# Merge stage fed from SBUF for the last head, last recurrence segments between merge steps, and two-bank tanh in a hybrid block

## The diff under test

The gate matmuls of a segment go to pairs of PSUM banks, and one tanh reads both banks (1024 columns); a window has two gate steps instead of four. The merge loads seven heads of RB from DRAM and takes the eighth from GTL in SBUF, with a wait on the segment's result; the last head's results are not stored. VectorE's segments 62 and 63 stand between the merge steps 0 to 10. Weights and rows for the merge are loaded in another order, the x rows are asked for four steps later, and the second row of gate constants (`gate_row(1)`) is written at step 16 of the merge; buffers are laid out anew.

```diff
--- before.py
+++ after.py
@@ -98,7 +98,8 @@
 
-    ps = [nc.alloc_psum_tensor(f"ps{i}", [128, 512], F32) for i in range(8)]
+    ps2 = [nc.alloc_psum_tensor(f"ps{i}", [128, 2, 512], F32) for i in range(4)]
+    ps = [ps2[i // 2][:, i % 2, :] for i in range(8)]
 
@@ -715,7 +716,8 @@
     al = Alloc(DYN)
-    WR = al("WR", [128, 8, 1024], BF16)
+    RB = [al(f"RB{i}", [128, 7, 512], BF16) for i in range(2)]
+    al.off = DYN + 16384
     WF = al("WF", [128, 4, 1024], BF16)
@@ -744,7 +746,7 @@
     LAST_BESIDE = ("cv cv gf gr gf gr cv cv gf gr gf gr", "gf gr gf gr gf gr gf gr", "md zy zy zy zy", "zy zy zy zy")
-    SPLIT = (3, 5)
+    SPLIT = 3
     unit_no, unit_evicted, unit_list = {}, [], {}
@@ -831,53 +833,46 @@
 
-        def gate_step(n):
-            h, di, d, oi, hf = segment(n // 2)
+        def gate_step(g):
+            h, di, d, oi, hf = segment(g)
             gs = slice((d * 8 + h) * 128, (d * 8 + h + 1) * 128)
-            c0 = hf * TH + (n % 2) * TW
             q.wait_ge("l_ub", 4 * h + conv_order(h).index(hf) + 1)
-            b = 2 * (n % 2)
-            q.wait_ge("l_tanh", 2 * (n - 2) + 1)
-            e.matmul(ps[b][:], lhsT=GA[:, gs], rhs=LUB[:, c0:c0 + TW], start=True, stop=True).then_inc(*inc("l_gmm"))
-            q.wait_ge("l_tanh", 2 * (n - 2) + 2)
-            e.matmul(ps[b + 1][:], lhsT=GX[:, gs], rhs=LUB[:, c0:c0 + TW], start=True, stop=True).then_inc(*inc("l_gmm"))
+            for x, weights in enumerate((GA, GX)):
+                q.wait_ge("l_tanh", 2 * (g - 1) + x + 1)
+                for i in range(2):
+                    c0 = hf * TH + i * TW
+                    ins = e.matmul(ps2[x][:, i, :], lhsT=weights[:, gs], rhs=LUB[:, c0:c0 + TW], start=True, stop=True)
+                ins.then_inc(*inc("l_gmm"))
 
...
             units = unit_list[w]
-            gate_step(4 * w)
-            gate_step(4 * w + 1)
-            for unit in units[:SPLIT[0]]:
+            gate_step(2 * w)
+            for unit in units[:SPLIT]:
                 beside(*unit)
-            gate_step(4 * w + 2)
-            for unit in units[SPLIT[0]:SPLIT[1]]:
+            gate_step(2 * w + 1)
+            for unit in units[SPLIT:]:
                 beside(*unit)
-            gate_step(4 * w + 3)
-            for unit in units[SPLIT[1]:]:
-                beside(*unit)
 
...
 
-        def tanh_step(n):
-            g = n // 2
+        def tanh_step(g):
             h, di, d, oi, hf = segment(g)
             r_, i_, a_ = LSET[g % 3]
-            b = 2 * (n % 2)
-            ts_ = slice((n % 2) * TW, (n % 2 + 1) * TW)
             q.wait_ge("l_h", g - 2)
...
                 q.wait_ge("y_st", 64)
-            q.wait_ge("l_gmm", 2 * n + 1)
-            e.activation(out=r_[:, ts_], in_=ps[b][:], func=AF.Tanh, bias=gab[:, d, h:h + 1], scale=0.5).then_inc(*inc("l_tanh"))
-            q.wait_ge("l_gmm", 2 * n + 2)
-            e.activation(out=i_[:, ts_], in_=ps[b + 1][:], func=AF.Tanh, bias=gxb[:, d, h:h + 1], scale=0.5).then_inc(*inc("l_tanh"))
+            for x, (dst, bias) in enumerate(((r_, gab), (i_, gxb))):
+                q.wait_ge("l_gmm", 2 * g + x + 1)
+                e.activation(out=dst[:].rearrange("p (i c) -> p i c", i=2), in_=ps2[x][:], func=AF.Tanh, bias=bias[:, d, h:h + 1],
+                             scale=0.5).then_inc(*inc("l_tanh"))
 
...
             r_, i_, a_ = LSET[g % 3]
-            q.wait_ge("l_tanh", 4 * g + 4)
+            q.wait_ge("l_tanh", 2 * g + 2)
             e.activation(out=a_[:], in_=r_[:], func=AF.Exp, bias=cnegh[:, d, h:h + 1], scale=cnegh[:, d, h:h + 1]).then_inc(*inc("l_exp"))
@@ -909,23 +904,18 @@
             units = unit_list[w]
-            tanh_step(4 * w)
-            tanh_step(4 * w + 1)
+            tanh_step(2 * w)
             decay(2 * w)
...
                 decay_square(2 * w)
-            for kind, head, k, u in units[:SPLIT[0]]:
+            for kind, head, k, u in units[:SPLIT]:
                 if kind in ("gf", "gr"):
                     gate(kind, head, k, u)
-            tanh_step(4 * w + 2)
-            for kind, head, k, u in units[SPLIT[0]:SPLIT[1]]:
-                if kind in ("gf", "gr"):
-                    gate(kind, head, k, u)
-            tanh_step(4 * w + 3)
+            tanh_step(2 * w + 1)
             decay(2 * w + 1)
...
                 decay_square(2 * w + 1)
-            for kind, head, k, u in units[SPLIT[1]:]:
+            for kind, head, k, u in units[SPLIT:]:
                 if kind in ("gf", "gr"):
@@ -1019,30 +1009,39 @@
             keep(*unit)
-        for w in range(33):
-            units = [u for u in unit_list[w] if u[0] in ("cv", "zx", "md")] if w < 32 else []
+        for w in range(32):
+            units = [u for u in unit_list[w] if u[0] in ("cv", "zx", "md")]
             if w > 0:
...
                 keep(*unit)
-            if w < 32 and not on_act(2 * w):
+            if not on_act(2 * w):
                 square(2 * w)
...
                 drive(2 * w - 1)
-                if w == 32:
-                    dve_merge(q, 0)
                 scan(2 * w - 1)
-                if w == 32:
-                    dve_merge(q, 1)
             for unit in units[2:]:
                 keep(*unit)
-            if w < 32 and not on_act(2 * w + 1):
+            if not on_act(2 * w + 1):
                 square(2 * w + 1)
...
                 both(2 * w - 1)
-        dve_merge(q, 2)
+        for t in range(NSTEP + 10):
+            dve_merge(q, t)
+            if t == 0:
+                drive(62)
+            if t == 2:
+                scan(62)
+            if t == 4:
+                both(62)
+            if t == 6:
+                drive(63)
+            if t == 8:
+                scan(63)
+            if t == 10:
+                both(63)
 
@@ -1057,7 +1056,7 @@
             if h > 0:
-                q.wait_ge("l_gmm", 4 * (8 * (h - 1) + 4 + pos) + 4)
+                q.wait_ge("l_gmm", 2 * (8 * (h - 1) + 4 + pos) + 2)
             e.tensor_copy(out=LUB[:, hf * TH:(hf + 1) * TH], in_=LU[:, hf * TH:(hf + 1) * TH]).then_inc(*inc("l_ub"))
@@ -1153,17 +1152,6 @@
                 sp_result(q, h - 1, 3)
-            if w == 31:
-                computed(q, "zy", 7, 3)
-                q.wait_ge("cv_w3", 160)
-                q.wait_ge("y_st", 64)
-                e.dma_start(out=WF[:], in_=wf_s).then_inc(*inc("wf_in", 16))
-                e.dma_start(out=YB[0][:], in_=y_s[0]).then_inc(*inc("yb0", 16))
-                for m in range(4):
-                    e.dma_start(out=WR[:, 2 * m:2 * m + 2, :], in_=wr_s[:, 2 * m:2 * m + 2, :]).then_inc(*inc(f"wr_in{m}", 16))
-                q.wait_ge("l_gc", 2)
-                for i in range(2):
-                    e.dma_start(out=row_s[i].rearrange("(j p) -> p j", p=128), in_=GC[:, i, :], allow_slow_non_contiguous=True).then_inc(*inc("row_st", 16))
             if p == 3 and h < 7:
@@ -1173,21 +1161,24 @@
     h2_end = al.off
-    RB = [al(f"RB{i}", [128, 8, 512], BF16) for i in range(2)]
-    WO = al("WO", [128, 8, 1024], BF16)
-    MG = [Alloc(ga_off)("MG0", [128, 8, 512], BF16), al("MG1", [128, 8, 512], BF16)]
+    WR = al("WR", [128, 8, 1024], BF16)
+    HAL = al("HAL", [128, 8, 64], BF16)
+    assert al.off <= lru_off
+    al.off = lru_off
+    XQ = [al(f"XQ{i}", [128, D], F32) for i in range(4)]
+    WO = [al("WO0", [128, 4, 1024], BF16)]
+    XQ += [al(f"XQ{4 + i}", [128, D], F32) for i in range(2)]
+    XSB = [al("XSB1", [128, D], F32)]
+    WO.append(al("WO1", [128, 4, 1024], BF16))
     GT = [al(f"GT{i}", [128, 512], F32) for i in range(2)]
-    XSB = [al("XSB0", [128, D], F32)]
-    XQ = [al(f"XQ{i}", [128, D], F32) for i in range(6)]
-    XSB.append(al("XSB1", [128, D], F32))
-    HAL = al("HAL", [128, 8, 64], BF16)
-    assert al.off <= gr_off
+    JUNKB = al("JUNKB", [128, D], BF16)
     al.off = gr_off
...
     GG += [Alloc(row_off + 4096 * i)(f"GG{2 + i}", [128, 2, 512], F32) for i in range(2)]
-    JUNKB = al("JUNKB", [128, D], BF16)
+    MG = [Alloc(ga_off)("MG0", [128, 8, 512], BF16), al("MG1", [128, 8, 512], BF16)]
     al.off = y_off + 9088
     HST = [al(f"HST{i}", [128, 8, 4, 128], BF16) for i in range(2)]
+    XSB = [al("XSB0", [128, D], F32)] + XSB
     x_q = x_d.rearrange("(q p) d -> q p d", p=128)
@@ -1204,16 +1195,12 @@
         def rows_r(blk):
-            if blk == 0:
-                computed(q, "cv", 7, 7)
-                evicted(q, "zx", 7, 7)
-                computed(q, "gf", 7, 7)
-                computed(q, "gr", 7, 7)
-            for i in range(4):
-                q.wait_ge(f"rst{i}", 16 * (8 if i <= blk // 2 else 7))
-            if blk >= 2:
+            if blk < 2:
+                for i in range(4):
+                    q.wait_ge(f"rst{i}", 16 * 7)
+            else:
                 q.wait_ge("b_mm", 16 * (blk - 1))
-            e.dma_start(out=RB[blk % 2][:], in_=r_s.rearrange("h p (b c) -> b p h c", c=512)[blk]).then_inc(*inc(f"rb{blk % 2}", 16))
```

(79 more changed lines are left out.)

## What the kernel has to compute

```python
def lru_coeffs(u, ga_w, ga_b, gx_w, gx_b, lam):          # 8 heads of 128 channels
    r = sigmoid(einsum("bnhi,hij->bnhj", uh, ga_w) + ga_b)
    i = sigmoid(einsum("bnhi,hij->bnhj", uh, gx_w) + gx_b)
    log_a = -LRU_C * r * softplus(-lam)
    a = exp(log_a)
    mult = sqrt(maximum(-expm1(2.0 * log_a), 1e-12))
    return a, mult * (i * u)

def merge_mixers(z_f, z_y, z_g, lru_h, w_f, w_r, w_o):    # lru_h = forward scan + backward scan
    f = fourier_mix(z_f) @ w_f
    r = (lru_h * gelu(z_y)) @ w_r
    g_f, g_r = split(sigmoid(z_g), 2, axis=-1)
    return (g_f * f + g_r * r) @ w_o

# block: projections, Fourier mix, recurrence, then
x = x + g1 * merge_mixers(z_f, z_y, z_g, hf + hb, w_fourier, w_lru_out, w_o)
x = x + g2 * conv_ffn(modulate(x, norm2_g, sh2, sc2), rows, ffn_w_up, ffn_conv_w, ffn_conv_b, ffn_w_down)
return rms_norm(x, final_g)
```

## The kernel as it stood

| | before |
|---|---|
| times of 3 runs | 2502.63 us median, 2496.58 to 2714.88 us |
| profiled execution: time, span of the slowest core | 2502.3 us, 2500.8 us |
| spans of the 8 cores | 2480.1 to 2500.8 us |
| busy: PE, DVE, ACT, POOL | 2217.1, 1747.2, 1251.6, 583.3 us |
| mean DMA rate | 172 GB/s |
| PE busy in 700 to 800, 800 to 900, 900 to 1000 us | 92.16, 90.62, 61.72 us |
| granted clock in the same stretches | 1.00, 1.00, 0.81 |

### One profiled run, no edit

How to read it: one execution, slowest core, us unless ns; L and a number is a source line. 1 busy time by engine, 2 the same in 40 slices (tenths; PEclk the granted TensorE clock), 3 DMA queues, 4 the chain that set the end, 5 groups by cost and what they waited for, 6 DMA issues and landing times.

```text
span 2500.8 us, 36331 instructions; the slowest of 8 cores (2480.1 to 2500.8 us)
## 1 busy us (share of the span) xinstructions
PE 2217.1 (89%) x11288; PEld 1086.5 (43%) x11288; DVE 1747.2 (70%) x2069; ACT 1251.6 (50%) x2143; POOL 583.3 (23%) x960
## 2 busy tenths in 40 slices
PE   1685689888999975999989999998999899999996
PEld 1442434333444432455544555554444455555442
DVE  1675658886888876777759888872347988885234
ACT  2564778887888882345454444432114344443101
POOL 1000022211221100333241233224131223323222
PEclk9897799999999997999999999999999999999998
DMA  9636299999878448999863444446884444444784
GB/s 170 173 127 179 93 185 154 166 155 158 177 152 183 152 131 249 264 274 279 264 169 105 113 122 126 136 113 205 293 290 120 113 116 127 125 130 117 249 288 142
DMA packets 301163, 430.23 MB, mean 172 GB/s; under 512 B 82048, under 2 KB 208896, under 8 KB 300720
## 3 DMA queue, kind: packets, MB, share of 16 engines
q1 hardware_dynamic: 195504, 309.41, 41.6%
q0 software_dynamic: 105472, 118.50, 25.1%
HBM read 317.34 MB, written 131.18 MB: 179 GB/s over the span
## 4 chain that ended last, share of the span: by engine, by line
PE 68%; ACT 6%; issue 5%; DMA 3%; SPq 2%; DVE 2%; POOL 0%; DVEq 0%; ACTq 0%; POOLq 0%
PE ps L1616 23%; PE ps L831 12%; PE ps L1674 11%; PE ps L1646 7%; PE ps L1291 4%; PE ps L1300 4%; PE ps L808 2%; PE ps L1284 2%; SPq L1562 1%; PE ps L1310 1%; ACT LR L895 1%; PE ps L843 1%; ACT L895 1%; ACT L873 1%; PE ps L841 1%
## 5 line engine op out<-in xcount | busy, mean ns | idle before, releaser
L1616 PE MATMUL ps<-H,rgn 128*128 128x512 bf16 (+1 forms) x3520 | 635.7, 343 | 0.9 <-ACT DU L1760 0.5
L1616 PEld LDWEIGHTS ps<-H,rgn 128*128 128x128 bf16 x3520 | 300.1, 98 | 341.3 <-issue 5.3
L1949 POOL DMA_DIRECT2D PB<-P x480 | 254.4, 600 | 583.8 <-DVE P L1869 496.0
L1840 DVE SCALAR_TENSOR_TENSOR ACG<-DU,TAP,ACG 128x1008 f32<-128x1008 bf16 (+1 forms) x224 | 280.7, 1253 | 1.7
L1840 DVE SCALAR_TENSOR_TENSOR ACV<-DU,TAP,ACV 128x1008 f32<-128x1008 bf16 (+1 forms) x224 | 280.7, 1253 | 0.8
L1735 ACT ACTIVATE U<-ps 128x512 bf16<-128x512 f32 x240 | 142.0, 600 | 276.0 <-PE ps L1616 241.8
L1646 PE MATMUL ps<-UT,DG 128*128 128x512 bf16 x960 | 227.8, 395 | 19.5 <-DMA UT<-U 11.5
L1869 DVE SCALAR_TENSOR_TENSOR P<-ps,FBQ,GTG 128x512 bf16<-128x512 f32 x120 | 89.7, 747 | 146.5 <-ACT GTG L1779 96.8
L1646 PEld LDWEIGHTS ps<-UT,DG 128*128 128x128 bf16 x960 | 136.5, 146 | 98.6 <-issue 30.7
L1760 ACT ACTIVATE DU<-ps 128x512 bf16<-128x512 f32 x112 | 82.7, 742 | 155.2 <-PE ps L1616 155.0
L1788 ACT ACTIVATE JUNKN<-XR 128x1024 bf16<-128x1024 f32 x32 | 33.5, 1048 | 237.8 <-DVE XR L1900 237.8
(11 more groups left out here) (188 smaller groups left out, 3674.8 us busy)
## 6 DMA issues: line engine op xcount, KB each, us to landing
UT<-U SPq DMA_DIRECT2D x480, 70.1 KB, 2.3
gate_s<-GR SPq DMA_DIRECT2D x128, 256.0 KB, 8.6
GG<-gate_s SPq DMA_DIRECT2D x64, 512.0 KB, 6.8
DG<-dg_s SPq DMA_DIRECT2D x60, 512.0 KB, 4.7
rgn<-wu_s SPq DMA_DIRECT2D x44, 512.0 KB, 6.0
rgn<-wd_s SPq DMA_DIRECT2D x40, 512.0 KB, 7.0
wdh<-wd_s SPq DMA_DIRECT2D x40, 512.0 KB, 6.2
XA<-x SPq DMA_DIRECT2D x8, 2048.0 KB, 10.7
```

What stands on the lines that cost most here:

```text
L1616: ins = e.matmul(o, lhsT=panel[:, kc, wi * 128:wi * 128 + 128], rhs=rhs, start=kc == 0, stop=kc == 7)
L1840: ins = e.scalar_tensor_tensor(out=a, in0=src[:, r0 + lo:r0 + hi, c0 + dc:c1 + dc], scalar=w, in1=a, op0=ALU.mult, op1=ALU.add)
L1949: e.dma_start(out=PB[32 * g:32 * g + 32, p_chunk(k), 512 * p:512 * p + 512], in_=P[p_buffer(k)][p:128:4, g, :]).then_inc(*inc("p_dmax" if ...
```

## Forecast, written ahead of the run

Bounds: TensorE nearly full in the recurrence, standing still 25.6 us at the seam; afterwards VectorE sets the pace of the first merge steps. Sum: -24 + 2 + 1 + 1 = -20 us, giving 2482 us, range 2462 to 2501 us.

## Timing with the edit

The kernel needs nearly the same time, 0.44% more.

The changed kernel takes 2509.33 us (median of 8 runs, lowest 2504.97). Its ratio to the kernel before is 1.0044, 95% interval 1.0034 to 1.0054: slower by some 11 us, where 20 us less had been forecast. In some runs of every kernel the cores of a die show a lower clock and the time is some per cent longer, as in four of the eight runs of the kernel before in this comparison (lowest 2496.58, median 2551.32 us); every ratio leaves such runs out.

What follows compares the result with a forecast made beforehand.

Steps and rivals of the forecast that it cites:

- the seam between recurrence and merge 22 us shorter: Seam to the merge: first merge steps need only seven stored heads, the eighth from SBUF; terms -24 and +2 us.
- the recurrence 1 us longer: Recurrence: TensorE waits for whole 1024-column tanhs instead of the first half; taken as 1 us worse.
- 1 us for the moved transfers: Merge: a slow 8 us row issue now inside it, and tokens fetched later, cost 1 us.
- up to 1 us more twice a head: Recurrence: after three units TensorE waits for whole 1024-column tanhs instead of the first half, up to 1 us more each time.
- 0.1 us of ScalarE saved in a segment: Recurrence: the halved count of tanh instructions saves about 0.1 us of ScalarE a segment.
- issue time on SyncE's queue: Merge: a slow 8 us row issue falls inside it; with tokens fetched later it costs 1 us.
- 24 us to merge step 8: Merge start: VectorE sets the pace from about 950 us; step 8 begins near 978 to 980 us, 24 us earlier.
- The prediction's strongest way to end slower: Recurrence: wider tanh steps hold TensorE 1.5 us more in each of 32 windows, 48 us; total 2530 us.
- 3 us of segment 63's 5 us: Merge: segment 63's scan and sums, 5 us, fall behind step 8; VectorE's share is below TensorE's, so 3 count.

## Looking back

### Why the prediction was wrong

The prediction was 2482 us, 20 us less than before; measured was a loss, ratio 1.0044 (1.0034 to 1.0054), some 11 us. Its sum had three parts: the seam between recurrence and merge 22 us shorter, the recurrence 1 us longer, and 1 us for the moved transfers. The first held as a mechanism and was too large, the other two failed.

**The main cause: the recurrence, counted at +1 us, cost +9 us, by the order of ScalarE's work.** As a mean of the cores it went from 588.4 to 597.3 us; three other kernels with the same two-bank gates took 594.8 to 595.1 us, so the cost is some 6 to 9 us. With the gates put back into four steps and the merge part kept, the kernel took 2494.8 us, ratio 0.9974 (0.9958 to 0.9990), and the recurrence 586.5 us; with the two-bank gates alone in the kernel before it took 2514.9 us, ratio 1.0058. So this part alone decides the sign. The prediction looked at the gate steps, where TensorE waits for a whole tanh instead of the first half, "up to 1 us more twice a head". That was about right: near 20 us of a head the wait rose from 1.28 + 0.20 us to 1.7 + 0.41 us, and at the head's start from 0.35 + 0.20 us to 0.78 + 0.41 us. But that figure means up to 16 us over eight heads (measured were 1.3 us a head, some 10 us), and the sum took 1 us for it without a reason. And it overlooked what else the merging of two steps moves: ScalarE now does two tanhs of 1.1 us and two exps of 1.24 us in a row before it evicts two gate units, so TensorE runs out of banks and waits 2.2 to 2.8 us at one place in each head where it had not waited before. With only these two evictions put ahead of the exps the recurrence took 579.4 us, 17.9 us less than in the changed kernel and 9.0 us less than in the kernel before, and the ratio was 0.9966 (0.9950 to 0.9981). The wide tanh by itself is therefore no loss: with the same merge part it takes 7.1 us less in this order than the four steps do, a gain that the prediction had not named. It had counted 0.1 us of ScalarE saved in a segment; ScalarE's busy time fell by 18 us, 0.3 us in each of 64.

**The clock turned long waits into lost time.** All waits together hardly grew, because others shrank: a wait of 1.8 us for VectorE to 0.9 us or nothing, one of 1.5 us for a gate eviction to 1.2 us, and one of 1.6 us for the eviction of GTL was gone. Over the whole recurrence TensorE stood still 1.7 us longer, but was busy 7.3 us longer with the same matmuls, and the time at half clock rose from 10.5 to 28.8 us. So most of the 8.9 us is the clock. In the fifth to seventh of the eight heads it can be seen head by head. Before the change no head of these three met the half clock on any core, and each took 78.3 us (the last of the three takes 1.7 us longer in every kernel, which is taken off here). After it the clock stayed whole in 14 of 24, which took 79.2 us, in agreement with 0.8 us more of idle time (6.95 to 7.71 us a head, sum of the gaps over 0.15 us). In 8 it fell to 0.50 behind the tanh wait and again behind the eviction wait, in 2 behind the eviction wait alone, and all ten took 80.9 us. With the evictions ahead none of the 24 fell at the second place; 5 fell behind the tanh wait, and these too took 76.7 us like the rest. The 1.7 us thus belong to the fall behind the eviction wait. The fall behind the tanh wait cost nothing there, and in the changed kernel later waits of the same head shrank after it (2.83 to 2.17 us, and one of 0.87 us was gone). The prediction had no term for the clock.

**The moved transfers, counted at +1 us, cost +7 us in one place and kept some 11 us from the seam.** Merge steps 16 to 23 went from 38.0 to 45.0 us. Two suspects stood there: the row write at step 16, or the x rows asked for four steps later. With the write at step 60 and the x rows left late the steps took 38.0 us on every core and the kernel 2501.5 us, ratio 1.0008: it was the write. The prediction priced it as issue time on SyncE's queue (8 us in the trace of before). There its issue took 0.4 to 0.8 us, and its price is its effect on the others: 4 KB in 1024 pieces of 4 bytes took 14.9 to 23.8 us to land; on the slowest core gate tiles of 512 KB took a median of 14.6 us between 1015 and 1085 us (7.3 us before the change, 5.7 us with the write moved away), and one load of x rows 23.6 us. The Trainium skill, DMA: Bandwidth & Descriptors, under "Why small descriptors are slow (HBM only)", says that each piece carries a fixed cost besides its bytes. The trace agrees in kind: in 128 pieces of 32 bytes the same 4 KB landed in 6.1 to 7.6 us. That other transfers are held up with it is what these runs show.

**The seam: the mechanism held, and the forecast gain was missed because of the slow write.** Forecast were 24 us to merge step 8; measured were 14.7. The store and load of the last head did leave the chain of waits, but the first row's write of gate constants now stands amid the loads that the earlier merge start needs, where before it had landed early in the 25.6 us in which TensorE stood still anyway. In the kernel with the gates in four steps the same stretch took 52.7 us; with both rows written in 128 pieces of 32 bytes it took 41.0 us, 25.4 us less than the 66.4 us before the change, and its profiled execution took 2479.6 us. That kernel leaves out a transposition of the constants and so computes something else; what a right kernel would pay for the transposition elsewhere is not measured. A moved wait was not enough: with SyncE's wait for the write placed behind two gate tiles the kernel took 2508.3 us, ratio 1.0028 (1.0012 to 1.0044), not clearly apart from the changed kernel.

**The balance.** Mean of the cores: +8.9 (recurrence), -14.7 (seam), +7.0 (steps 16 to 23), +2 (the rest) = +3 us. The cores that set the time, one in each trace, have +10.7, -11.8, +6.5 and +2, which makes the +7 us between the two profiled executions. The prediction's strongest way to end slower, that the wider tanh steps hold TensorE 1.5 us more in each of 32 windows, named the right stage and the wrong instructions: the tanh waits grew by 1.3 us a head of four windows, the eviction wait came to 2.2 to 2.8 us. A slip of the prediction's sum is small beside this: it counts 3 us of segment 63's 5 us and adds 2. What stays open is why the wait for a tanh or an eviction brings the half clock in some heads and cores and not in others.

### What to carry to other kernels

When two short steps of an engine are merged into one, list what stood between them: an eviction that another engine needed is now behind the whole block, and the cure can be a reordering of two lines. An in-order engine that is nearly always busy (ScalarE, 89.0 of 100 us here) and frees TensorE's banks needs its evictions first and its long private work after. A total of waits that hardly moves can hide a loss: look at the longest single waits and at the granted clock behind them. Price a transfer of 4-byte pieces by what runs beside it, not by its bytes or its issue, and before moving work into a former standstill see which slow transfers were landing in that standstill.

### What the runs showed of the hardware

- In the fifth to seventh of the recurrence's eight heads, on eight cores, a half clock of 3.4 us followed waits of TensorE of 1.7 + 0.4 us in 8 of 24 cases and a wait of 2.2 to 2.8 us in 10 of 24, while the kernel before, with waits of 1.3 + 0.2 us and of 1.8 us, kept the whole clock in all 24. Heads in which it fell behind the longer wait took 1.7 us more. With that wait removed, 5 of 24 still fell behind the shorter one and took no more time than the others.
- Writing 4 KB in 1024 pieces of 4 bytes took 15 to 24 us to land beside other loads, in 128 pieces of 32 bytes 6 to 8 us. The loads of 512 KB around the first kind (1015 to 1085 us, slowest core) took a median of 14.6 us (gate tiles) and 15.6 us (x rows), where the kernel before, without such a write there, had 7.3 and 9.5 us. The same slow write at merge step 60, with hardly a load behind it, cost the kernel nothing.
- A tanh over two PSUM banks (1024 columns) takes 1.11 us and the next one starts 1.0 us after it; two of 512 columns start 0.57 us apart, 1.14 us for the same columns.
